# Fourier mixing as the other work of the first attention block, in buffers that later weights and rows take over

**Profiler page.** How to read it: one execution, slowest core, us unless ns; L and a number is a source line. 1 busy time by engine, 2 the same in 40 slices (tenths; PEclk the granted TensorE clock), 3 DMA queues, 4 the chain that set the end, 5 groups by cost and what they waited for, 6 DMA issues and landing times. The chain is left out here.

```text
span 4996.5 us, 71233 instructions; the slowest of 8 cores (4974.6 to 4996.5 us)
## 1 busy us (share of the span) xinstructions
PE 4261.4 (85%) x20224; PEld 1620.6 (32%) x20224; DVE 2286.9 (46%) x3438; ACT 2759.9 (55%) x3686; POOL 1186.2 (24%) x1258
## 2 busy tenths in 40 slices
PE   5653588999999999999857555899999999999988
PEld 2221222333333333333323212233333333333333
DVE  5762134454444445354348722434454435454443
ACT  3431496666666666664125426866666666666621
POOL 4762201122221203031147501112020202021221
PEclk9875599999999999999978857999999999999999
DMA  8979204253534444342467442033333323242433
GB/s 163 167 137 135 72 5 116 84 140 81 147 103 122 116 108 123 100 131 85 139 148 162 129 79 72 17 120 96 114 107 100 115 88 123 72 135 72 131 118 106
DMA packets 469845, 547.59 MB, mean 110 GB/s; under 512 B 325600, under 2 KB 360416, under 8 KB 467168
## 3 DMA queue, kind: packets, MB, share of 16 engines
q1 hardware_dynamic: 365248, 489.54, 33.4%
q0 software_dynamic: 104224, 53.49, 9.3%
HBM read 436.76 MB, written 125.83 MB: 113 GB/s over the span
## 5 line engine op out<-in xcount | busy, mean ns | idle before, releaser
L1066 ACT ACTIVATE s_pt<-p_psS 128x1024 bf16<-128x1024 f32 x2048 | 1977.2, 1021 | 1075.5 <-PE p_psS L1013 1075.2
L1026 PE MATMUL p_psO<-s_pt,s_V 128*128 128x512 bf16 x4096 | 1064.3, 383 | 4.4 <-ACT s_pt L1066 2.6
L992 PE MATMUL p_pA<-s_h2T,s_wr 128*128 128x512 bf16 x2816 | 708.2, 382 | 55.8 <-DMA s_h2T<-s_h 44.6
L1013 PE MATMUL p_psS<-s_q,s_kT 64*128 64x512 bf16 x4096 | 652.8, 385 | 92.9 <-ACT s_pt L1066 58.2
L992 PE MATMUL p_pB<-s_h2T,s_wr 128*128 128x512 bf16 x2816 | 704.9, 381 | 2.7 <-DVE s_aT L1130 2.7
L1124 DVE SCALAR_TENSOR_TENSOR s_sg<-s_sg,p_pA 128x512 f32<-128x512 f32 x352 | 242.1, 688 | 861.0 <-ACT s_sg L1057 860.5
L1026 PEld LDWEIGHTS p_psO<-s_pt,s_V 128*128 128x128 bf16 x4096 | 388.7, 98 | 497.3 <-issue 59.6
L456 PE MATMUL p_pz<-s_w_in,s_xT 128*128 128x512 bf16 x1536 | 391.6, 418 | 181.5 <-DMA s_xT<-s_xb 181.2
L1171 POOL TENSOR_TENSOR s_sqa<-s_y 128x512 f32<-128x512 f32 x48 | 51.3, 1070 | 1695.6 <-DVE s_y L1091 1695.6
L992 PEld LDWEIGHTS p_pA<-s_h2T,s_wr 128*128 128x128 bf16 x2816 | 252.1, 98 | 455.0 <-issue 201.4
L992 PEld LDWEIGHTS p_pB<-s_h2T,s_wr 128*128 128x128 bf16 x2816 | 257.0, 98 | 385.4 <-issue 114.4
(11 more groups left out here) (103 smaller groups left out, 3864.4 us busy)
## 6 DMA issues: line engine op xcount, KB each, us to landing
s_wr<-wgu_d SPq DMA_DIRECT2D x352, 512.0 KB, 3.7
s_wr<-wo_d SPq DMA_DIRECT2D x64, 512.0 KB, 3.3
out<-s_xo SPq DMA_DIRECT2D x64, 512.0 KB, 3.1
s_xd<-out SPq DMA_DIRECT2D x64, 512.0 KB, 3.7
out<-s_xd SPq DMA_DIRECT2D x64, 512.0 KB, 2.7
s_xs<-x SPq DMA_DIRECT2D x32, 512.0 KB, 5.4
s_xo<-x SPq DMA_DIRECT2D x32, 512.0 KB, 4.9
s_xs<-out SPq DMA_DIRECT2D x32, 512.0 KB, 4.1
```

Of the source, the lines that this page charges most:

```text
L992: mm = e.matmul(out=(pA if kind == "g" else pB)[:], lhsT=w[:, col:col + 128], rhs=h2T[:, m, :], start=(m == 0), stop=(m == 7))
L1013: mm = e.matmul(out=psS[k % 2][:, e_ * 512:(e_ + 1) * 512], lhsT=kT[64 * e_:64 * e_ + 64, kt * 128:(kt + 1) * 128], rhs=q[b % 2][64 * e_:6 ...
L1026: mm = e.matmul(out=psO[:, e_ * 512:(e_ + 1) * 512], lhsT=V[:, kt, 64 * e_:64 * e_ + 128], rhs=pt[k % 4][:, e_ * 512:(e_ + 1) * 512], star ...
L1066: e.activation(out=pt[k % 4][:], in_=psS[k % 2][:], func=AF.Exp, scale=0.125).then_inc(p_done.h, 1)
```

**Starting point.**

| what | before |
|---|---|
| median of 3 runs | 5036.39 us (5005.06 to 5356.04) |
| the profiled execution, its time | 4998.12 us |
| its span | 4996.5 us |
| TensorE (PE) matmul busy | 4261.4 us (85%) |
| ScalarE (ACT) busy | 2759.9 us (55%) |
| VectorE (DVE) busy | 2286.9 us (46%) |
| GpSimd (POOL) busy | 1186.2 us (24%) |
| DMA moved | 547.59 MB, mean 110 GB/s |

**Reference program.**

```python
def fourier_mix(h):
    b, s, _ = h.shape
    hg = h.reshape(b, s, FNET_GROUPS, HEAD_DIM).astype(jnp.float32)
    y = jnp.fft.fft2(hg, axes=(1, 3), norm="ortho").real
    return y.reshape(b, s, FNET_WIDTH).astype(h.dtype)
...
    z = h @ w_in
    y_f = fourier_mix(z[..., :o0])                                # 256 channels
    y_s = spatial_gating(z[..., o0:o1], sgu_w, sgu_b, sgu_g)      # 256 channels
    y_a = gqa_attention(z[..., o1:o2], z[..., o2:o3], z[..., o3:], g_q, g_k, tabs)   # 8 q heads of 64
    y = jnp.concatenate([rmsnorm(y_f, g_mix[:a0]), rmsnorm(y_s, g_mix[a0:a1]), rmsnorm(y_a, g_mix[a1:])], axis=-1)
    return y @ w_out
...
    for l in range(DEPTH):
        h = rmsnorm(x, g_pre_mix[l])
        m = hybrid_mixer(h, ...)
        x = x + rmsnorm(m, g_post_mix[l])
        h = rmsnorm(x, g_pre_ffn[l])
        f = (jax.nn.silu(h @ w_gate[l]) * (h @ w_up[l])) @ w_down[l]       # D_FF = 2816
        x = x + rmsnorm(f, g_post_ffn[l])
```

**Patch.** Stage F is gone as a stage. Its three steps become pieces "1", "2" and "3" of stage M, in slots 3 to 16, 24 to 45 and 46 to 61 of the first block, with pA and pB as accumulators. Step 1 takes two halves of the columns in one matmul (f1 holds its matrix twice on the diagonal, 64 rows), so it has 32 matmuls of 64 rows in place of 64 of 32. All copies out of the accumulators, and the squares, are VectorE's. The Fourier buffers lie where w_d, yT, wr, h2T and the later buffers lie after them; so w_down, the first weight chunks, yT and the first rows of x are loaded from slot 68 on, once the Fourier rows are stored. The weights' rewriting of the first layer takes all of stage P's tiles and slots 20 to 54.

```diff
                             e.tensor_tensor(out=qrs[s][:], in0=qss[s][:], in1=neghalf[:, 0:10], op=ALU.pow).then_inc(q_root.h, 1)
-                        if t < 11:
-                            e.dma_start(out=w_d[:, 2 * t:2 * t + 2, :],
-                                        in_=T["w_down"][l, t * 256:(t + 1) * 256, :].rearrange("(k p) n -> p k n", p=128)
-                                        ).then_inc(wd_land.h, 16)
-                        if l == 0 and 8 <= t < NT:
-                            cast(e, l, t - 8)
+                        if l == 0 and t < NT:
+                            cast(e, l, t)
...
-        def stage_F(l):
-            with contextlib.ExitStack() as st:
...
             def segments():
+                yield 3, 17, [("1", n, 0, 0) for n in range(32)]
+                yield 24, 46, [("2", n, 0, 0) for n in range(64)]
+                yield 46, 62, [("3", n, 0, 0) for n in range(32)]
...
-            size = {"r": 1, "o": 8, "g": 8, "u": 8, "d": 22}
+            size = {"1": 1, "2": 1, "3": 1, "r": 1, "o": 8, "g": 8, "u": 8, "d": 22}
...
-            bank_a = [it for it in order if it[0] in "rgo" or (it[0] == "d" and it[3] == 0)]
-            bank_b = [it for it in order if it[0] in "uo" or (it[0] == "d" and it[3] == 1)]
+            bank_a = [it for it in order if it[0] in "rgo" or (it[0] in "123" and it[1] % 2 == 0) or (it[0] == "d" and it[3] == 0)]
+            bank_b = [it for it in order if it[0] in "uo" or (it[0] in "123" and it[1] % 2 == 1) or (it[0] == "d" and it[3] == 1)]
...
+                with contextlib.ExitStack() as fst:
+                    f1 = sb("f1", [64, 128], BF16, fst)
+                    f2 = sb("f2", [128, 32, 3, 128], BF16, fst)
+                    f3 = sb("f3", [128, 2, 128], BF16, fst)
+                    xin = [sb("xin%d" % i, [64, 2048], BF16, fst) for i in range(2)]
+                    t1s = [sb("t1s%d" % i, [128, 2048], BF16, fst) for i in range(2)]
+                    T2 = sb("T2", [128, 64, 256], BF16, fst)
+                    GT = sb("GT", [128, 2, 2, S], BF16, fst)
+                    gmf = sb("gmf", [128, 256], F32, fst)
+                    yf = [sb("yf%d" % i, [128, 256], F32, fst) for i in range(8)]
+                    fjunk = sb("fjunk", [128, 256], F32, fst)
+                    fss = [sb("fss%d" % i, [128, 1], F32, fst) for i in range(8)]
+                    frs = [sb("frs%d" % i, [128, 1], F32, fst) for i in range(8)]
+                    yfb = [sb("yfb%d" % i, [128, 256], BF16, fst) for i in range(4)]
+                w_d = sb("w_d", [128, NFF, D], BF16, st)
                 yT = sb("yT", [128, 4, 512], BF16, st)
-                yTa = [sb("yTa%d" % i, [128, 4, 512], BF16, st) for i in range(2)]
                 wr = [sb("wr%d" % i, [128, 2048], BF16, st) for i in range(NW)]
...
+                def load_xin(e, ci):
+                    if ci >= 2:
+                        e.wait_ge(c1_done.h, c1_done(4 * (ci - 1)))
+                    for h in range(2):
+                        c0 = 16384 * h + 2048 * ci
+                        e.dma_start(out=xin[ci % 2][32 * h:32 * h + 32, :], in_=xflat[:, c0:c0 + 2048]).then_inc(xin_land[ci % 2].h, 16)
+                def store_t1(e, ci):
+                    for it in (("1", 4 * ci + 2, 0, 0), ("1", 4 * ci + 3, 0, 0)):
+                        free_of(e, it)
+                    for h in range(2):
+                        c0 = 16384 * h + 2048 * ci
+                        e.dma_start(out=tflat[:, c0:c0 + 2048], in_=t1s[ci % 2][64 * h:64 * h + 64, :]).then_inc(t1_out[ci % 2].h, 16)
+                def free_of(e, it):
+                    if it[1] % 2 == 0:
+                        e.wait_ge(a_free.h, a_free(nth_a[it] + 1))
+                    else:
+                        e.wait_ge(b_free.h, b_free(nth_b[it] + 1))
+                def fourier_stored(e):
+                    for b in range(4):
+                        e.wait_ge(yf_out[b].h, yf_out[b](128))
+                yv = y_d.rearrange("(kp kt) c -> kt kp c", kt=32)
                 def sync_slot(e, s):
+                    for it in ended[s]:
+                        if it[0] == "1" and it[1] % 4 == 3:
+                            ci = it[1] // 4
+                            if ci + 2 < 8:
+                                load_xin(e, ci + 2)
+                            store_t1(e, ci)
+                    for it in ended[s - 4] if s >= 4 else []:
+                        if it[0] == "3":
+                            t = it[1]
+                            e.wait_ge(yf_done.h, yf_done(t + 1))
+                            e.dma_start(out=yv[t, :, 0:256], in_=yfb[t % 4][:]).then_inc(yf_out[t % 4].h, 16)
+                    if s == 68:
+                        fourier_stored(e)
+                        for n in range(NW):
+                            e.wait_ge(cast_done.h, 16 * 50 * (l + 1))
+                            load_chunk(e, n)
+                        load_yT(e, 0)
+                        load_xo(e, 0)
+                        load_xo(e, 1)
...
                     load_q(e, 0)
+                    e.dma_start(out=f1[:], in_=T["f1"]).then_inc(ftab_land.h, 16)
+                    load_xin(e, 0)
+                    load_xin(e, 1)
                     load_q(e, 1)
-                    load_yT(e, 0)
+                    e.dma_start(out=f2[:], in_=T["f2"]).then_inc(ftab_land.h, 16)
+                    e.dma_start(out=f3[:], in_=T["f3"]).then_inc(ftab_land.h, 16)
+                    e.dma_start(out=gmf[:], in_=pbcast(T["g_mix"][l, 0:256])).then_inc(ftab_land.h, 16)
                     e.dma_start(out=gma[64:128, :], in_=T["g_mix"][l, 768:1024].rearrange("(j p) -> p j", p=64),
                                 allow_slow_non_contiguous=True).then_inc(gma_land.h, 16)
...
-                    load_xo(e, 0)
-                    load_xo(e, 1)
-                    for n in range(NW):
-                        e.wait_ge(cast_done.h, 16 * 50 * (l + 1))
-                        load_chunk(e, n)
                     for s in range(NSLOT + TURN + 1):
...
+                    p = (pA, pB)[c % 2]
+                    if kind == "1":
+                        if c == 0:
+                            e.wait_ge(ftab_land.h, ftab_land(64))
+                        if c % 4 == 0:
+                            e.wait_ge(xin_land[c // 4 % 2].h, xin_land[c // 4 % 2](32 * (c // 8 + 1)))
+                        e.matmul(out=p[:], lhsT=f1[:], rhs=xin[c // 4 % 2][:, (c % 4) * 512:(c % 4 + 1) * 512],
+                                 start=True, stop=True).then_inc(c1_done.h, 1)
+                        return
+                    if kind == "2":
+                        kt, j = c // 2, c % 2
+                        if c == 0:
+                            e.wait_ge(t2_land.h, 16 * 16)
+                        e.matmul(out=p[:, 0:256], lhsT=T2[:, kt, j * 128:(j + 1) * 128],
+                                 rhs=f2[:, kt, 1:3, :].rearrange("p a k -> p (a k)"), start=True, stop=False)
+                        e.matmul(out=p[:, 0:256], lhsT=T2[:, 32 + kt, j * 128:(j + 1) * 128],
+                                 rhs=f2[:, kt, 0:2, :].rearrange("p a k -> p (a k)"), start=False, stop=True).then_inc(c2_done.h, 1)
+                        return
+                    if kind == "3":
+                        if c == 0:
+                            free_of(e, ("2", 62, 0, 0))
+                            free_of(e, ("2", 63, 0, 0))
+                        for j in range(2):
+                            for ri in range(2):
+                                mm = e.matmul(out=p[:, j * 128:(j + 1) * 128], lhsT=GTv[j][:, ri, c, :],
+                                              rhs=f3[:, ri, :], start=(ri == 0), stop=(ri == 1))
+                        mm.then_inc(c3_done.h, 1)
+                        return
...
+                        for it in ended[s - 3] if s >= 3 else []:
+                            if it[0] == "3":
+                                n = it[1]
+                                if n == 0:
+                                    e.wait_ge(ftab_land.h, ftab_land(64))
+                                if n >= 4:
+                                    e.wait_ge(yf_out[n % 4].h, yf_out[n % 4](16 * (n // 4)))
+                                e.wait_ge(f_root.h, f_root(n + 1))
+                                e.scalar_tensor_tensor(out=yfb[n % 4][:], in0=yf[n % 8][:], scalar=frs[n % 8][:, 0:1], in1=gmf[:],
+                                                       op0=ALU.mult, op1=ALU.mult).then_inc(yf_done.h, 1)
+                        for it in ended[s - 1] if s else []:
+                            if it[0] == "3":
+                                n = it[1]
+                                free_of(e, it)
+                                if n:
+                                    e.wait_ge(f_sq.h, f_sq(n))
+                                e.scalar_tensor_tensor(out=fjunk[:], in0=yf[n % 8][:], scalar=1.0 / 256, in1=yf[n % 8][:],
```

(104 more changed lines are left out.)

148 lines of the change are left out of this document (removed).

**Effect.** The edit saved 3.9% of the run time.

The changed kernel took 4820.2 us (median of 4 runs, 4814.62 to 4824.77) and is faster: the ratio to the kernel before is 0.9609, 95% interval 0.9561 to 0.9657.

What follows compares the result with a forecast made beforehand. The Fourier stage stood alone between projection and attention, TensorE mostly waiting. 5036 - 417 - 10 + 150 = 4759 us; with undisturbed runs nearer 5005, the forecast was 4745 us, range 4660 to 4830.

Steps and rivals of the forecast that it cites:

- the main term: Gap from the projection's last matmul to the first score matmul, 254 and 221 us: 225 and 192 go, 417 together.
- one turn of stages: What remains of each gap between projection and attention: one change of stages with its loads, about 29 us.
- The projection without the w_down loads: Projection stage: it loses the w_down loads, credited with a saving of 10 us.
- What is given back: Time lost again in the first attention blocks, as TensorE takes slots in order: 75 us a layer, 150 in all.
- Step 1 of the Fourier mixing: First Fourier step, planned in 14 slots (28 us) of the first block: DMA paces it again, costing 35 us a layer.
- VectorE's crowded step 3: Third Fourier step in the first block: VectorE, taking over ScalarE's copies, is all but full, costing 15 us a layer.
- The late loads at slot 68: Weight chunks, yT and residual rows asked for six slots before use, then 11 w_down loads: 25 us a layer.
- The strongest way to no gain: Strided T2 and late weight loads hold in-order TensorE 210 us or more a layer: about 5030 us; within 2% 0.05.

**Why the prediction missed its range.**

**The direction and the main term were right.** The prediction took the time between the projection's last matmul and attention's first as what the change removes, but for one turn of stages: 417 us in both layers. From the last projection matmul to the first exp 434.6 us went (475.0 to 40.4). The turn that is left is 18 us to the first score matmul, not 29: the first work is now the scores, and their load of q is issued ahead of the Fourier tables. The projection without the w_down loads was to save 10 us and saved 18.5.

**What is given back was mis-sized: 75 us a layer were expected, 134 were measured in the first two blocks.** This is the step that failed: in all 268 us came back there in place of 150, more than the 26 us that the two savings above brought beyond their forecast could make up. The median of 4820.2 us is 75 us above the forecast of 4745 and just inside the range of 4660 to 4830; by the measured ratio, 0.9609 of the 5036.39 us of before is 4839 us, 9 us outside it. The terms, by layer:

- Step 1 of the Fourier mixing, paced by its DMA traffic, was to cost 35 us. It cost 56 and 54 (slots 3 to 16, 27.5 us before, 83.8 and 81.0 after). The mechanism was right but not alone: tables (9.9 us of waits), input (12.0) and the store behind every second copy (18.2 + 1.5) each stop TensorE in turn. With four buffers in place of two step 1 fell by about 30 us, half of which came back as a longer wait for T2, and the kernel took 4792.9 us.
- The middle, slots 24 to 45, was in no term. It cost 36 us, 15 of them waiting for the turned T2. The prediction had read that TensorE sat idle for 43 us until T2 landed in the stage before and charged that nowhere. Of the T2 wait 8 to 9 us are one load: the last of the sixteen is issued only when the one before it has landed, on every core. Of the other 21 us some 10 are three pieces a slot on two accumulators, each of which VectorE must empty first: with pieces that fill a whole accumulator these slots took 69.5 us in place of 80. The rest of the 21 was not taken apart.
- VectorE's crowded step 3 was to cost 15 us and cost 16.6, with VectorE busy for 44 of its 49 us. The late loads at slot 68 were to cost 25 and cost 29 and 25 in the second block. Here the forecast held. With the load of yT issued first, ahead of the weight chunks and so of w_down's loads too, the kernel took 4767.4 us and the 30 us wait for yT was gone. In the trace of the changed kernel the chunks had landed 29 us before yT did, so the load that yT waited for was in the main w_down's; the prediction had counted these eleven loads in this term.

**What the terms left out as a whole.** The main cause of the outcome is that a serial chain of 211 us (181 in the second layer) was put under 130 us of attention. A chain of load, step 1, store, turned load, step 2, step 3 does not get shorter by having company; so what the change can win per layer is about the attention's 130 us and the turns of the stages, not the 200 to 240 us that the stage's gap was long, and the block must be at least as long as the chain: 238 us against 130. The number that shows it is the run with the first block's attention cut to an eighth of its columns in 31 of 32 key tiles: ScalarE's work fell from 112 to 28 us over the chain, and the block from 237.8 only to 211.1 us, the total by 50 us and not by the 210 that added-up work would give. The prediction added two local delays (35 and 15 us) to the block of 130 us instead of asking how long the chain takes alone, and so made 180 us of what became 237.8. The company is not free either: in the second layer, where the chain alone had taken 181 us, it took 212 under attention, and the block fell from 235.5 to 210.1 us when attention was thinned.

**The strongest way to no gain** was that the T2 loads and the late weight loads hold the in-order TensorE 210 us or more a layer. Both holds were there, with 134 us a layer for everything. With T2 in eight loads of 16 partitions in place of sixteen of 8 the kernel took 4789.8 to 4794.8 us. That edit, step 2 in pieces of a whole accumulator and yT first, all together, took 4724.4 us, under the forecast of 4745.

**What stays open.** How much the lower clock adds: in the run with thin attention TensorE ran at 0.54 of full speed and in the changed kernel at 0.83, so how long the chain would be alone at full speed is not measured; an estimate that halves all of TensorE's 94 us of those 194 gives 147 us at the least, still more than the 130 us of attention. What holds the last of the sixteen T2 loads back, and so whether the run with eight loads gained by their shape (a single load of 8 partitions landed in 8.1 us, one of 16 in 7.6) or by sending the last one in time. And how yT would land with w_down's loads alone moved.

**What to carry to other kernels.**

Before a stage is laid under another, follow its longest dependent chain (load, compute, store, turned load, compute) and compare that with the time of the stage above it: the pair takes at least the longer of the two, and on in-order engines every wait of the chain stops the host as well, so pieces belong in slots after their data has landed, not where their work would fit (no run here moved them). Count the accumulators against the pieces of a slot. And where buffers are shared in time, the first thing that the host needs after the switch is to be loaded first.

**What the runs showed of the hardware that was not expected.**

A transposing load took 25.8 us to issue while eleven loads of w_down on GpSimd's queue kept the DMA engines full (share 1.09 from 609 to 638 us, where a packet's whole time counts in the window in which it starts), and 4.2 us when it was issued ahead of them; while it was being issued nothing else of its queue went out. The five chunks of 512 KB ahead of it on its own queue had landed 11 us before its issue ended, and right behind a single chunk, without w_down's loads, such a load took 4.3 us. A turned load of 512-byte runs from GpSimd's queue, alone in flight, took 8.1 us with 8 partitions (256 KB) and 7.6 us with 16 (512 KB). With sixteen such loads a layer the last was issued only 0.4 to 0.5 us after the one before had landed, in all 80 cases of the five kernels that have them, 7.9 to 24.4 us behind that one's issue; with eight loads the last was not held. And the granted clock was 0.50 over the Fourier stage before, where TensorE was busy for 86 of 212 us, 0.83 over the same work between attention's matmuls (142 of 222 us), and 0.54 when attention was thinned there (94 of 194 us).
